# A new beginning for a hybrid attention layer, with weights cast straight into their slots and a fourth slot

## The chip, the cores and the metric

One Trainium2 chip, all 8 cores, each running the same program on its own part of the tokens, with no exchange between them. The metric is the device time of one execution in microseconds, which is that of the slowest core; lower is better. Engines are called PE (TensorE), DVE (VectorE), ACT (ScalarE), POOL (GpSimd) and SP (SyncE).

## What is computed

One encoder layer on ten sequences of 8192 tokens, 1024 features each. In short:

```
ada = silu(c) @ w_ada + b_ada;  shift, scale, gate = split(ada, 3)      # one row for each sequence
h = rms_norm(x, g_pre) * (1 + scale) + shift
qa, ka, va, za, qb, kb, vb, zb, ga, gb = split(h @ w_in)
oa = neighbourhood_attention(qa, ka, va, rpb) * silu(za)                # 8 heads, 64-wide token grid, learned bias
ob = sliding_window_attention(qb, kb, vb, sink) * silu(zb)              # 8 heads, 2 key heads, |t-s| <= 128, ALiBi
merged = sigmoid(ga) * (oa @ w_pa) + sigmoid(gb) * (ob @ w_pb)
y = x + gate * rms_norm(merged @ w_out, g_post)
```

## The kernel before

Each core has 20 blocks of 512 tokens. A block's work is written as a list of items by `work_order` (L83), and PE, ACT, DVE and POOL each walk the same list and do their share of each item, so that the list is the order on every engine. A block k has 28 steps of scores, exponential, table product and values (16 of the neighbourhood attention, 12 of the sliding window). Between the steps stand fills, which are matmul groups into one of four PSUM banks (`MM`): queries QB, gates Z, then for the block before it the groups G and P (gated projections, units H0 to H7), transposes T of the block two ahead, QA of the next block, keys KA and values VA of the block two ahead, and the output groups Y (units OUT0 and OUT1). A bank may be filled again when the engine that empties it is done (`emptied`, L434).

**Weights.** The projections use 17 units of weights (`UNITS`), each up to 1 MB in bf16. In the beginning POOL's DMA queue casts all f32 weights into a DRAM copy, `win_bf` (`conv`, L1014): KA, VA, KVB and QA first, the others in `late_convs` (L1020), which POOL issues in the midst of the norms of key block 1. The sources are slices of the weight matrices, so that a source row holds 512 values at most (in QB 64, in the H units 128), and a unit of 1 MB has 1024 rows. SP's queue loads a unit from the copy into one of three slots of `wbuf` (`load_unit`, L1097), when the unit that held the slot is finished; SP takes the units in the order of use, one after the other. The order at the end and the beginning of a block is OUT0 and OUT1 (used in turn), KVB, QB, ZA, H0. QB takes the slot of OUT0.

**The beginning.** SP issues eight small constants, the table constants and then w_ada in twelve blocks of 1 MB through three slots that lie in `hT` (L1113 to L1123). PE multiplies with w_ada as the stationary operand: 128 matmuls of 8 columns (L602), each result of 8 columns is copied by DVE (L919). Sixteen matmuls with w_ada as moving operand follow for the gate part (L611), and DVE makes the gate row (L933, L936). An f32 matmul has two records in the trace. Only then come the transposes of key block 0, the norms of key block 1 and so on, by the first two lines of the list:

```
order += norm_items(0) + four("T", 0) + norm_items(1) + four("KA", 0) + four("VA", 0) + [("KB", 0), ("VB", 0)]
order += four("T", 1) + four("KA", 1) + four("VA", 1) + [("KB", 1), ("VB", 1)] + four("QA", 0)
order.append(("tables",))
```

ACT evicts the transposes with scale and shift (L716), which needs `mod`, made of w_ada's product. `tables` makes the bias tables: ACT the exponentials (L676, L679), DVE the products TN, DN and TS (L879, L889, L894). They stand between QA and the first step of block 0.

**A norm item.** ACT squares and sums a tile of x (NS, L698), POOL makes the row scale (L1058, L1061), ACT multiplies (NC, L704). x tiles come by ACT's DMA queue in 4 KB rows. The result of a block's last group is scaled by a row scale from POOL (L1080, L1083), added to x by DVE (L987) and stored by POOL (L1089); before it POOL loads the next x tile (`load_xr`, L1037), for which it waits until the store from that buffer has landed.

Of the kernel before, what the change touches and what calls it, by code (L numbers as in the profile page):

```python
# [12 lines left out]
D_IN = 5376  # L13
# [5 lines left out]
NW = 3  # L19
# [5 lines left out]
N_CST = 2496  # L25
# [57 lines left out]
def work_order(n_tb):  # L83
    order = []
    order += norm_items(0) + four("T", 0) + norm_items(1) + four("KA", 0) + four("VA", 0) + [("KB", 0), ("VB", 0)]
    order += four("T", 1) + four("KA", 1) + four("VA", 1) + [("KB", 1), ("VB", 1)] + four("QA", 0)
    order.append(("tables",))
    order += [("X", 2, 0), ("X", 2, 1)]
    lagging = []
# [22 lines left out]
    for k in range(n_tb):  # L112
# [3 lines left out]
        hs = h_items(k - 1) if k > 0 else []  # L116
# [76 lines left out]
FILLS = ("T", "KA", "KB", "VB", "VA", "QA", "QB", "Z", "G", "P", "Y", "turn")  # L193
# [97 lines left out]
def build(n_tb):  # L291
# [18 lines left out]
    w_in = din("w_in", [D, D_IN])  # L310
    w_pa = din("w_pa", [512, D])
    w_pb = din("w_pb", [512, D])
    w_out = din("w_out", [D, D])
    sink = din("sink", [128, 8])
    rpbx = din("rpbx", [128, 4, 1024])
    cst = din("cst", [128, N_CST])
    ind = din("ind", [128, 2])
    y = nc.dram_tensor("y", [n_own * 128, D], F32, kind="ExternalOutput").ap()
    win_bf = nc.dram_tensor("win_bf", [len(UNITS), 128, 8, 512], BF16).ap()
    ggd = nc.dram_tensor("ggd", [8, D], F32).ap()  # L320
    win_r = w_in.rearrange("(kc p) c -> p kc c", p=128)
    wpa_r = w_pa.rearrange("(kc p) c -> p kc c", p=128)
    wpb_r = w_pb.rearrange("(kc p) c -> p kc c", p=128)
    wout_r = w_out.rearrange("(kc p) c -> p kc c", p=128)
# [11 lines left out]
    wbuf = sb("wbuf", [128, NW, 8, 512], BF16)  # L336
# [28 lines left out]
    idb = sb("idb", [128, 128], BF16)  # L365

# [8 lines left out]
    rp = [oT_f[:, 0, :], oT_f[:, 1, :], mT_f[:, 0, :], mT_f[:, 1, :]]  # L375
    TB_f = TN[:].rearrange("p a b c d -> p (a b c d)").bitcast(F32)
    siluT = TB_f[:, 0:64].rearrange("p (a b) -> p a b", b=8)
    adaT = TB_f[:, 64:192].rearrange("p (a b) -> p a b", b=8)
    cs = xr[:].rearrange("p a b -> p (a b)")
    c_eye, c_swd = cs[:, 0:128], cs[:, 128:512].rearrange("p (a b) -> p a b", b=128)  # L380
    c_swm, c_grid = cs[:, 512:896].rearrange("p (a b) -> p a b", b=128), cs[:, 896:2176].rearrange("p (g q) -> p g q", g=2)
    c_more = cs[:, 2176:2496].rearrange("p (n r) -> p n r", r=32)
    gate_b, gate_g, gate_row = m12[0:8, 0:2, :], th[0:8, 0:2, :], t1[0:8, :]

    d_cv = {nm: sem("d_cv_" + nm) for nm in UNITS}
    d_wb = [sem("d_wb%d" % s) for s in range(NW)]
# [4 lines left out]
    d_y = [sem("d_y%d" % j) for j in range(NXR)]  # L391
    d_ggd, d_gg = sem("d_ggd"), sem("d_gg")
# [11 lines left out]
    N_CONST = 16 * 8  # L404
    N_TAB = 12 + 12 + 3
# [28 lines left out]
    def emptied(item):  # L434
# [16 lines left out]
        if what == "G":  # L451
            return s_th, C.th[item] + 1
        if what == "P":
            return s_m, 16 * k + 2 * item[2] + item[3] + 1
# [10 lines left out]
    def pe_prog(e):  # L465
# [6 lines left out]
        def unit_of_work(item):  # L472
            j = C.unit[unit_of(item)]
            e.wait_ge(d_wb[j % NW], 16 * (j // NW + 1))
            return j % NW

        def rows(item, lhs, ws):
            bank = bank_of(item)
            for kc in range(8):
                m = e.matmul(bank[:, :], lhsT=lhs(kc), rhs=wbuf[:, ws, kc, :], start=(kc == 0), stop=(kc == 7))  # L480
            m.then_inc(s_fill, 1)

        def key_features(item, ws, c0):
            bank = bank_of(item)
            o = (item[1] % 3) * 512
            for kc in range(8):
                m = e.matmul(bank[:, :], lhsT=wbuf[:, ws, kc, c0:c0 + 128], rhs=hT[:, kc, o:o + 512],  # L487
                             start=(kc == 0), stop=(kc == 7))
            m.then_inc(s_fill, 1)

        def query_features(item, ws, c0):
# [3 lines left out]
            if k % 3 < 2:  # L495
                for kc in range(8):
                    m = e.matmul(bank[:, :], lhsT=wbuf[:, ws, kc, c0:c0 + 128], rhs=hT[:, kc, o:o + 512],  # L497
                                 start=(kc == 0), stop=(kc == 7))
            else:
                for a in (0, 256):  # L500
                    for kc in range(8):
                        m = e.matmul(bank[:, a:a + 256], lhsT=wbuf[:, ws, kc, c0:c0 + 128],  # L502
# [55 lines left out]
        def values(s):  # L558
            k, kind, x, y = s
            if kind == 0 and x == 0 and y == 0:  # L560
                e.wait_ge(s_VA, 4 * (k + 2))
                if k == 0:
                    e.wait_ge(s_memset, 3)
                    e.wait_ge(s_ggrow, 2)
# [29 lines left out]
        for blk in range(8):  # L594
            wv = wst[:, blk % 3, :].rearrange("p (a b) -> p a b", b=256)
            e.wait_ge(d_wst[blk % 3], 16 * (blk // 3 + 1))
            for j2 in range(2):
                fc = 2 * blk + j2
                if fc >= 2:
                    e.wait_ge(s_ada, fc - 1)  # L600
                for kc in range(8):
                    m = e.matmul(OB[fc % 2][:, 0:8], lhsT=wv[:, kc, j2 * 128:(j2 + 1) * 128], rhs=siluT[:, kc, :],  # L602
                                 start=(kc == 0), stop=(kc == 7))
                m.then_inc(s_adamm, 1)
        e.wait_ge(s_ada, 16)
        for g in range(4):
            half, k2 = g // 2, g % 2
            wv = wst[:, (8 + g) % 3, :].rearrange("p (a b) -> p a b", b=512)
            e.wait_ge(d_wst[(8 + g) % 3], 16 * ((8 + g) // 3 + 1))
            for kk in range(4):  # L610
                m = e.matmul(OB[half][0:8, :], lhsT=siluT[:, 4 * k2 + kk, :], rhs=wv[:, kk, :],  # L611
                             start=(k2 == 0 and kk == 0), stop=(k2 == 1 and kk == 3))
            m.then_inc(s_adamm, 1)
# [479 lines left out]
    def sp_prog(e):  # L1093
# [30 lines left out]
        for j in range(NW):  # L1124
            load_unit(j)
# [141 lines left out]
```

## Time and profile before

| | |
|---|---|
| median of 3 runs | 2780.53 us (2770.33 to 2781.55) |
| profiled execution | 2780.29 us |
| its slowest core (6), first to last instruction | 2778.4 us |
| spans of the 8 cores | 2735.8 to 2778.4 us |
| busy: PE, DVE, ACT, POOL | 2571.7, 1461.0, 1346.6, 470.1 us |
| PE busy by slices of 69.5 us | 3, 8, 6, 6, then 9 tenths (the last 7) |
| moved by DMA | 469.72 MB, 300174 packets |

The page shows PE as the engine that is busy nearly always, but for the first four slices of 69 us. A row of a group of instructions names the line, the engine, the operation, what is written from what, and how often; L numbers are those of the code above. In the DMA view the share of a queue is the time that its packets took, as a share of the 16 engines' time in that stretch; MB are those written, and a cast reads twice as many. A wait is put down to what came last.

### The profile page before, as it was taken

How to read it: one execution, taken by the hardware profiler on the slowest of the kernel's cores; microseconds unless marked ns; L12 is line 12 of the kernel's file. 1: busy time of each engine (PE TensorE's matmuls, PEld its weight loads, DVE VectorE, ACT ScalarE, POOL GpSimd, SP SyncE). 2: the span in 40 equal slices, each digit the busy share in tenths (PEclk: the TensorE clock that was granted, in tenths of full speed). 3: DMA queues.
4: the chain of work that ended last, by engine and by line, in shares of the span. 5: the costliest groups of instructions: out<-in, count | busy, mean ns of one | idle time of the engine just before them, and what ended most of it. 6: DMA issues, size and time to landing. Idle time of an engine off the chain costs nothing.

```text
span 2778.4 us, 58072 instructions; the slowest of 8 cores (2735.8 to 2778.4 us)
## 1 busy us (share of the span) xinstructions
PE 2571.7 (93%) x18924; PEld 1403.3 (51%) x19240; DVE 1461.0 (53%) x2803; ACT 1346.6 (48%) x2188; POOL 470.1 (17%) x703
## 2 busy tenths in 40 slices
PE   3866999999999999999999999999999999999997
PEld 3633455555455564555554555645555545546443
DVE  0025445556664555566554565645556565555673
ACT  1144454554554555555555554545555554555442
POOL 1041011121211111121212111111212121111122
PEclk9976899999999999999999999999999999999999
DMA  9699546463645555463645545464636454554554
GB/s 179 197 136 156 141 153 186 147 194 135 206 156 188 168 161 185 154 204 134 219 154 193 170 167 180 148 194 146 197 133 213 150 188 154 174 183 141 171 159 148
DMA packets 300174, 469.72 MB, mean 169 GB/s; under 512 B 44120, under 2 KB 244824, under 8 KB 279280
## 3 DMA queue, kind: packets, MB, share of 16 engines
q1 hardware_dynamic: 223024, 322.84, 36.0%
q0 software_dynamic: 64768, 99.10, 15.2%
q10 hardware_dynamic: 12096, 44.05, 4.6%
q8 instruction: 169, 2.77, 0.4%
q14 instruction: 117, 0.96, 0.1%
HBM read 439.18 MB, written 57.18 MB: 179 GB/s over the span
## 4 chain that ended last, share of the span: by engine, by line
PE 74%; DMA 11%; issue 6%; ACT 3%; DVE 3%; POOL 3%; SPq 1%; ACTq 0%; DVEq 0%; POOLq 0%
PE MM L497 26%; PE MM L502 12%; PE MM L652 10%; PE MM L480 9%; DMA y<-xr 6%; PE MM L487 4%; PE S L543 3%; PE OB L578 3%; DMA wbuf<-win_bf 3%; DMA hT<-w_ada 2%; PE S L550 2%; ACT PT L765 2%; PE OB L602 1%; PE MM L513 1%; POOL win_bf L1015 1%
## 5 line engine op out<-in xcount | busy, mean ns | idle before, releaser
L497 PE MATMUL MM<-hT,wbuf 128*128 128x512 bf16 x3446 | 843.2, 386 | 37.0 <-DMA wbuf<-win_bf 18.9
L765 ACT ACTIVATE PT<-S 128x1024 bf16<-128x1024 f32 (+1 forms) x560 | 539.4, 963 | 281.3 <-PE S L550 161.4
L497 PEld LDWEIGHTS MM<-hT,wbuf 128*128 128x128 bf16 x3584 | 327.6, 99 | 407.0 <-issue 100.2
L743 ACT ACTIVATE th<-MM 128x512 f32<-128x512 f32 x480 | 289.1, 602 | 470.0 <-PE MM L497 329.7
L502 PE MATMUL MM<-hT,wbuf 128*128 128x256 bf16 x3072 | 373.1, 275 | 16.8 <-DMA wbuf<-win_bf 10.6
L502 PEld LDWEIGHTS MM<-hT,wbuf 128*128 128x128 bf16 x3072 | 291.0, 99 | 72.0 <-issue 34.5
L1073 POOL TENSOR_TENSOR mT<-m 128x512 bf16<-128x512 f32 x160 | 203.6, 1272 | 649.4 <-DVE m L968 590.6
L480 PE MATMUL MM<-wbuf,mT 128*128 128x512 bf16 x1222 | 295.7, 379 | 7.5 <-POOL mT L1073 2.6
L652 PE MATMUL MM<-oT,wbuf 128*128 128x512 bf16 x1203 | 295.4, 379 | 6.3 <-issue 3.0
L802 DVE TENSOR_TENSOR PT<-PT,TS 128x1024 bf16<-128x1024 bf16 x230 | 166.0, 722 | 246.1 <-ACT PT L765 245.8
L968 DVE SCALAR_TENSOR_TENSOR m<-th,MM 128x512 f32<-128x512 f32 x320 | 214.4, 684 | 107.2 <-PE MM L652 104.9
L826 DVE TENSOR_TENSOR PT<-PT,TN 128x768 bf16<-128x768 bf16 (+1 forms) x160 | 111.3, 696 | 250.4 <-ACT PT L765 250.1
L487 PE MATMUL MM<-hT,wbuf 128*128 128x512 bf16 x819 | 199.1, 388 | 11.1 <-ACT hT L716 9.9
L480 PEld LDWEIGHTS MM<-wbuf,mT 128*128 128x128 bf16 x1280 | 114.5, 98 | 135.6 <-issue 20.4
L753 ACT ACTIVATE ysq<-MM 128x512 bf16<-128x512 f32 x160 | 95.5, 597 | 168.6 <-PE MM L480 163.9
L652 PEld LDWEIGHTS MM<-oT,wbuf 128*128 128x128 bf16 x1280 | 112.0, 98 | 125.9 <-issue 17.3
L716 ACT ACTIVATE hT<-MM,mod 128x512 bf16<-128x512 bf16 (+1 forms) x200 | 128.5, 743 | 83.5 <-PE MM L513 83.5
L480 PE MATMUL MM<-wbuf,hT 128*128 128x512 bf16 x650 | 157.4, 391 | 12.2 <-ACT KA L730 10.7
L578 PEld LDWEIGHTS OB<-VA,PT 128*128 128x128 bf16 x2560 | 123.7, 99 | 83.6 <-issue 32.1
L578 PE MATMUL OB<-VA,PT 128*128 128x65 bf16 x2560 | 136.0, 195 | 25.1 <-DVE oabS L845 12.2
L959 DVE SCALAR_TENSOR_TENSOR sz<-th,MM 128x512 bf16<-128x512 f32 x160 | 109.6, 685 | 80.1 <-ACT th L743 79.0
L822 DVE SCALAR_TENSOR_TENSOR PT<-PT,small,TN 128x768 bf16<-128x768 bf16 (+1 forms) x80 | 96.1, 1201 | 103.1 <-ACT PT L765 102.9
(86 smaller groups left out, 2518.7 us busy)
## 6 DMA issues: line engine op xcount, KB each, us to landing
wbuf<-win_bf SPq DMA_DIRECT2D x160, 1024.0 KB, 5.4
wbuf<-win_bf SPq DMA_DIRECT2D x160, 768.0 KB, 6.3
xs<-xe ACTq DMA_DIRECT2D x84, 512.0 KB, 5.1
xr<-xe POOLq DMA_DIRECT2D x80, 512.0 KB, 5.1
y<-xr POOLq DMA_DIRECT2D x80, 512.0 KB, 5.9
hT<-w_ada SPq DMA_DIRECT2D x12, 1024.0 KB, 7.1
wbuf<-win_bf SPq DMA_DIRECT2D x20, 512.0 KB, 4.4
win_bf<-w_in POOLq DMA_DIRECT2D x5, 1024.0 KB, 34.2
```

The costliest lines, as they stand in the source:

```text
L480: m = e.matmul(bank[:, :], lhsT=lhs(kc), rhs=wbuf[:, ws, kc, :], start=(kc == 0), stop=(kc == 7))
L487: m = e.matmul(bank[:, :], lhsT=wbuf[:, ws, kc, c0:c0 + 128], rhs=hT[:, kc, o:o + 512], start=(kc == 0), stop=(kc == 7))
L497: m = e.matmul(bank[:, :], lhsT=wbuf[:, ws, kc, c0:c0 + 128], rhs=hT[:, kc, o:o + 512], start=(kc == 0), stop=(kc == 7))
L502: m = e.matmul(bank[:, a:a + 256], lhsT=wbuf[:, ws, kc, c0:c0 + 128], rhs=block_tokens(k, kc, a, a + 256), start=(kc == 0), stop=(kc == 7))
L578: m = e.matmul(OB[u % 2][:, j * 65:(j + 1) * 65], lhsT=pt[:, (j % 2) * 2 + j // 2, q:q + 128], rhs=VA[:, (k + g) % 2, b, 4 * x + j, :], st ...
L652: m = e.matmul(bank[:, :], lhsT=wbuf[:, ws, pi * 4 + c, 256:384], rhs=oT[:, k % 2, pi * 4 + c, :], start=(c == 0), stop=(c == 3))
L716: e.activation(out=hT[:, kc, o + a:o + b], in_=bank[:, kc2 * 512 + a:kc2 * 512 + b], func=AF.Identity, scale=mod[:, 0, kc, s:s + 1], bias= ...
L743: e.activation(out=th[:, i % 2, :], in_=bank[:, :], func=AF.Tanh, scale=0.5).then_inc(s_th, 1)
L765: e.activation(out=pt, in_=sc, func=AF.Exp).then_inc(s_exp, 1)
L802: e.tensor_tensor(out=pt, in0=pt, in1=TS[:, y, :], op=ALU.mult).then_inc(s_p, 1)
L968: e.scalar_tensor_tensor(out=m12[:, pi, :], in0=th[:, i % 2, :], scalar=1.0, in1=bank[:, :], op0=ALU.add, op1=ALU.mult).then_inc(s_m, 1)
L1073: e.tensor_tensor(out=mT[:, fc, :], in0=m12[:, 0, :], in1=m12[:, 1, :], op=ALU.add).then_inc(s_mT, 1)
```

## The change

- **Weights.** The host lays each unit out as one array of 128 rows, each row with all 8 row chunks of the matrix (`w_unit`); a unit's row is 16 KB of f32 (12 KB for an H unit, 8 KB for KVB). `wbuf` has four slots. The first seven units (KA, VA, KVB, QA, QB, ZA, ZB) are cast by POOL's queue straight from there into their slots (`load_direct`), QB, ZA and ZB when the unit before them in the slot is finished, and SP writes them back to the DRAM copy from the slot, for later blocks. The ten others are cast DRAM to DRAM, one DMA for each, after the last of the seven. In later loads a row of an H unit is 6 KB, before it was 768 bytes.
- **w_ada** comes in eight blocks of 128 rows by 2048 columns and is the moving operand of 32 matmuls that gather in four banks; a copy by DVE and 16 small matmuls against the identity bring the result to feature rows. The gate's 1024 columns are loaded apart into eight idle buffers, and its 16 matmuls are two fills of block 0.
- **Order.** The norms of both key blocks come first, the transposes of block 0 run in the middle of w_ada's matmuls (ACT's norm of block 1 waits for them), KA of both blocks stands together, and the tables are in seven parts between the VA groups. The table constants and tables lie in other buffers.

```diff
-NW = 3
+DIRECT = ("KA", "VA", "KVB", "QA", "QB", "ZA", "ZB")
+NW = 4
...
-    order += norm_items(0) + four("T", 0) + norm_items(1) + four("KA", 0) + four("VA", 0) + [("KB", 0), ("VB", 0)]
-    order += four("T", 1) + four("KA", 1) + four("VA", 1) + [("KB", 1), ("VB", 1)] + four("QA", 0)
-    order.append(("tables",))
+    order += norm_items(0) + norm_items(1) + four("T", 0) + four("KA", 0) + four("T", 1) + four("KA", 1)
     order += [("X", 2, 0), ("X", 2, 1)]
+    va = four("VA", 0) + four("VA", 1)
+    for i in range(7):
+        order += va[i:i + 1] + [("tables", i)]
+    order += va[7:] + [("KB", 0), ("VB", 0), ("KB", 1), ("VB", 1)] + four("QA", 0)
...
-        hs = h_items(k - 1) if k > 0 else []
+        hs = h_items(k - 1) if k > 0 else [("gate", 0, 0), ("gate", 0, 1)]
...
+        for kc in range(8):
+            e.wait_ge(d_wst[kc % 3], 16 * (kc // 3 + 1))
+            for c in range(4):
+                m = e.matmul(ada_bank[c], lhsT=siluT[:, kc, :], rhs=wst[:, kc % 3, c * 512:(c + 1) * 512],
+                             start=(kc == 0), stop=(kc == 7))
+                if kc == 7 or c == 3:
+                    m.then_inc(s_adamm, 1)
+            if kc == 3:
+                e.wait_ge(s_idb, 1)
+                for q in range(4):
+                    transposes(("T", 0, q))
+        e.wait_ge(s_ada, 4)
+        for fc in range(16):
+            m = e.matmul(OB[0][:, fc * 8:(fc + 1) * 8], lhsT=ada_row[:, fc // 4, (fc % 4) * 128:(fc % 4 + 1) * 128],
+                         rhs=c_eye[0:8, 0:8], start=(fc == 0), stop=(fc == 15), skip_group_check=True)
+        m.then_inc(s_adamm, 1)
...
+            elif what == "gate":
+                if item[2] == 0:
+                    e.wait_ge(d_gst, 16 * 8)
+                bank = bank_of(item)
+                for kc in range(8):
+                    m = e.matmul(bank[0:8, :], lhsT=siluT[:, kc, :], rhs=gst[kc][:, item[2] * 512:(item[2] + 1) * 512],
+                                 start=(kc == 0), stop=(kc == 7))
+                m.then_inc(s_fill, 1)
...
+                if k == 1 and t == 0:
+                    e.wait_ge(s_fill, C.fill["T", 0, 3] + 1)
...
+        def load_direct(j):
+            nm = units[j][0]
+            if j >= NW:
+                e.wait_ge(s_fill, C.unit_end[units[j - NW]])
+                e.wait_ge(d_cv[units[j - NW][0]], 16)
+            e.dma_start(out=wbuf[:, j % NW, 0:8 * U_W[nm]], in_=w_unit[nm]).then_inc(d_wc[nm], 16)
...
+            if C.fill.get(item) in after:
+                j = after[C.fill[item]]
+                load_direct(j)
+                if j == n_direct - 1:
+                    for nm in UNITS:
+                        if nm not in DIRECT:
+                            e.dma_start(out=w_bf[nm], in_=w_unit[nm]).then_inc(d_cv[nm], 16)
...
         def load_unit(j):
             nm, k = units[j]
+            if j < n_direct:
+                e.wait_ge(d_wc[nm], 16)
+                e.dma_start(out=w_bf[nm], in_=wbuf[:, j % NW, 0:8 * U_W[nm]]).then_inc(d_cv[nm], 16)
+                return
+            e.wait_ge(s_fill, C.unit_end[units[j - NW]])
+            if j - NW < n_direct:
+                e.wait_ge(d_cv[units[j - NW][0]], 16)
+            if k <= 2:
+                e.wait_ge(d_cv[nm], 16)
+            e.dma_start(out=wbuf[:, j % NW, 0:8 * U_W[nm]], in_=w_bf[nm]).then_inc(d_wb[j % NW], 16)
...
+        for kc in range(8):
+            if kc >= 3:
+                e.wait_ge(s_adamm, kc - 2)
+            e.dma_start(out=wst[:, kc % 3, :], in_=wada_r[:, kc, 0:2048]).then_inc(d_wst[kc % 3], 16)
+        for j in range(3):
             load_unit(j)
+        e.dma_start(out=cb[:, 0:N_CB], in_=cst[:, N_CA:N_CA + N_CB]).then_inc(d_rp, 16)
         for o in range(4):
             e.dma_start(out=rp[o], in_=rpbx[:, o, :]).then_inc(d_rp, 16)
+        load_unit(3)
+        for kc in range(8):
+            e.dma_start(out=gst[kc], in_=wada_r[:, kc, 2048:3072]).then_inc(d_gst, 16)
+        e.wait_ge(s_tab, tab_end[3])
+        e.dma_start(out=gp8[:, 0, :], in_=b_gate8).then_inc(d_gp8, 16)
+        e.dma_start(out=gp8[:, 1, :], in_=g_post8).then_inc(d_gp8, 16)
```

## Rows read from the trace of the kernel before

**Rows 1.** The view of all cores: span in us, mean granted TensorE clock.

```profile
core 1: 2767.9 us, clock 0.980
...
core 6: 2778.4 us, clock 0.974
```

**Rows 2.** The chain of waits, 0 to 420 us, core 6: start, us, what.

```profile
16.21 45.81 DMA hT<-w_ada
62.26 41.11 PE OB L602 x192
...
145.22 14.30 POOL win_bf L1015 x17
```

**Rows 3.** The DMA view, 0 to 60 us: queue: packets, MB, share.

```profile
q0 software_dynamic: 4050, 3.57, 52.1%
q1 hardware_dynamic: 4441, 4.83, 34.1%
q10 hardware_dynamic: 576, 2.10, 12.2%
```

**Rows 4.** The same: casts of 140 to 260 us; SP over the span.

```profile
q0 software_dynamic: 32053, 8.58, 84.6%
...
q1 hardware_dynamic: 223024, 322.84, 36.0%
```

**Rows 5.** The timeline, 17 to 175 us: start, us, what [idle before].

```profile
17.20 1.28 ACT L685 ACT_TABLE_LOAD   x1 [17.20 <-DMA small<-ind]
...
106.44 0.14 PEld L611 LDWEIGHTS OB<-hT,TN 128*8 128x8 f32 x1 [0.72 <-issue]
...
109.23 0.09 PEld L611 LDWEIGHTS OB<-hT,TN 128*8 128x8 f32 x1 [0.34 <-issue]
...
123.38 3.46 ACT L716 ACTIVATE hT<-MM,mod 128x512 bf16<-128x512 bf16 x5
...
166.87 8.15 PE L487 MATMUL MM<-hT,wbuf 128*128 128x512 bf16 x31 [4.96 <-ACT hT L716]
```

**Rows 6.** The timeline by engine, 177 to 234 us: PE, DVE, POOL, ACT.

```profile
197.36 0.37 PE L543 MATMUL S<-QA,KA 64*128 64x192 bf16 x4 [1.16 <-ACT QA L724]
...
177.22 0.69 DVE L951 CAST VA<-MM 128x512 bf16<-128x512 f32 x1 [16.23 <-PE MM L480]
...
198.00 5.83 DVE L879 TENSOR_TENSOR TN<-oT,xr 128x768 bf16<-128x768 f32 x6 [9.59 <-ACT oT L676]
...
209.50 1.61 DVE L889 TENSOR_TENSOR DN<-mT,xr 64x384 bf16<-64x384 f32 x3
...
216.12 3.50 DVE L894 TENSOR_TENSOR TS<-TS,xr 128x1024 bf16<-128x1024 bf16 x3
...
229.95 1.72 POOL L1015 DMA_DIRECT2D win_bf<-w_out  x2 [5.10 <-issue]
...
232.72 1.15 ACT L704 ACTIVATE xn<-xs,small 128x1024 bf16<-128x1024 f32 x1 [17.26 <-POOL small L1061]
```

**Rows 7.** Block 0, two stretches: PE, PEld, DVE, ACT, POOL busy, clock, DMA.

```profile
197.00:241.00 44.00, 17.79 (x86) 6.74 (x89) 29.52 (x44) 20.32 (x44) 14.03 (x20) 0.62 1.17 158
241.00:315.00 74.00, 64.16 (x454) 31.34 (x459) 42.42 (x95) 39.94 (x56) 1.48 (x4) 0.76 0.91 147
```

**Rows 8.** Waits, 340 to 2778 us (us, times, longest), two timeline rows.

```profile
POOL xr L1041 <- DMA y<-xr: 281.3, 51, 10.7
...
PE MM L497 <- DMA wbuf<-win_bf: 18.9, 12, 2.4
...
PE OB L578 <- DVE oabS L845: 12.2, 4, 4.0
...
PE MM L502 <- DMA wbuf<-win_bf: 10.6, 6, 2.5
...
575.44 1.67 PE L497 MATMUL MM<-hT,wbuf 128*128 128x512 bf16 x7 [1.82 <-DMA wbuf<-win_bf]
...
960.65 2.80 PE L497 MATMUL MM<-hT,wbuf 128*128 128x512 bf16 x7 [2.31 <-DMA wbuf<-win_bf]
```

More of the change, by code:

```diff
@@ L403, in build, with weights @@
     s_ssy, s_sy, s_ry, s_t1, s_xo = (sem(n) for n in ("ssy", "sy", "ry", "t1", "xo"))
-    N_CONST = 16 * 8
-    N_TAB = 12 + 12 + 3
+    N_CONST = 16 * 6
+    tab_end = [6, 12, 18, 24, 25, 26, 27]
+    units = sorted(C.unit, key=C.unit.get)
+    direct = [j for j, (nm, k) in enumerate(units) if nm in DIRECT and nm not in [u[0] for u in units[:j]]]
+    n_direct = len(direct)
+    assert direct == list(range(n_direct))
+    def weights(ws, nm):
+        return wbuf[:, ws, 0:8 * U_W[nm]].rearrange("p (a b) -> p a b", a=8)
     def col(c, b=0):
@@ L452, in emptied @@
             return s_th, C.th[item] + 1
+        if what == "gate":
+            return s_ggrow, item[2] + 1
         if what == "P":
@@ L473, in unit_of_work, with rows, key_features @@
             j = C.unit[unit_of(item)]
-            e.wait_ge(d_wb[j % NW], 16 * (j // NW + 1))
-            return j % NW
-        def rows(item, lhs, ws):
+            if j < n_direct:
+                e.wait_ge(d_wc[units[j][0]], 16)
+            else:
+                e.wait_ge(d_wb[j % NW], 16 * sum(i % NW == j % NW for i in range(n_direct, j + 1)))
+            return weights(j % NW, units[j][0])
+        def rows(item, lhs, w):
             bank = bank_of(item)
             for kc in range(8):
-                m = e.matmul(bank[:, :], lhsT=lhs(kc), rhs=wbuf[:, ws, kc, :], start=(kc == 0), stop=(kc == 7))
+                m = e.matmul(bank[:, :], lhsT=lhs(kc), rhs=w[:, kc, :], start=(kc == 0), stop=(kc == 7))
             m.then_inc(s_fill, 1)
-        def key_features(item, ws, c0):
+        def key_features(item, w, c0):
             bank = bank_of(item)
@@ L593, in pe_prog @@
         e.wait_ge(s_silu, 3)
[L594 to L613, printed above, removed]
-        e.wait_ge(s_idb, 1)
+        for kc in range(8):
[14 more added lines that the diff above has]
+        m.then_inc(s_adamm, 1)
         for item in order:
@@ L766, in act_prog @@
             elif what == "tables":
-                tables()
+                tables(k)
     def dve_prog(e):
@@ L1093, in sp_prog @@
     def sp_prog(e):
-        units = sorted(C.unit, key=C.unit.get)
-        first = set()
         def load_unit(j):
             nm, k = units[j]
-            if j >= NW:
-                e.wait_ge(s_fill, C.unit_end[units[j - NW]])
-            if nm not in first:
-                first.add(nm)
-                e.wait_ge(d_cv[nm], 16 * (8 if nm == "QB" else 4 if nm[0] == "H" else 1))
-            w = U_W[nm]
-            e.dma_start(out=wbuf[:, j % NW, :, 0:w], in_=win_bf[UI[nm], :, :, 0:w]).then_inc(d_wb[j % NW], 16)
@@ L1216, in prep_inputs @@
     }
+    for nm in UNITS:
+        common["w_" + nm] = np.ascontiguousarray(chunks(unit[nm]).reshape(128, -1))
     in_maps = []
```

258 lines of the change are left out of this document (117 added, 141 removed).

## The prediction

> **What bounds the kernel now.** The times per core come first: the slowest core spans 2778.4 us, its neighbour 2767.9 [rows 1]. The profiled execution took 2780.3 us, 1.9 us more than that span, and the median of the three runs is 2780.5, so a sum made against the trace carries over unchanged. A measurement of this kernel can tell a difference of about 0.5%, 14 us.
>
> The chain of waits shows where the beginning goes [rows 2]: until 62 us the wait for w_ada, then 41 us of TensorE multiplying by w_ada, and from 145 us POOL issuing casts. From 315 us (the first scores of block 1) TensorE is busy nearly all the time, so there only a TensorE wait that disappears is worth anything. The change therefore has two terms: the beginning up to block 1, and the weight waits after it. Nothing else in blocks 1 to 19 changes its arithmetic.
>
> **The beginning.** *Loads.* In the first 60 us the cast queue used 52.1% of the 16 DMA engines for 3.57 MB written: 31 us of all engines, 8.8 us for each MB. The SP queue took 4.2 us for each MB, the ACT queue 3.5 [rows 3]. The same four casts remain (3.67 MB written), only with 8 KB rows. No row shows a cast with such rows. Nearest is 8.8 us/MB, so 32 us; the bounds are 26 us (its 7.3 MB read, at ACT's 3.5) and 43 us (the 84.6% of 120 us for 8.58 MB that the later casts took [rows 4]). Ahead of the last w_ada block lie further: 8.4 MB of w_ada, now in 8 KB rows, at 3.4 us/MB, the ACT queue's price, 28 us (bounds 26, the 3.1 of SP's whole queue [rows 4], and 35); six x tiles, of which two land before the casts begin, 7 us net; constants and the first table part, 2 us; and 5 us before the casts run. Sum: the last w_ada block lands at about 76 us (65 to 92). Order within the sum does not matter, since the engines are full throughout. The small constants, which let ACT start at 17.2 us now [rows 5], will sit between long cast rows and come at some 30 us; the loads cover that.
>
> *w_ada on TensorE.* The 256 records of L602 go. In their place stand 32 f32 matmuls of 512 columns. The gate matmuls of L611 are the same kind and have two records each: a record took 0.86 us at the 1.2 GHz level and 0.43 at 2.4 [rows 5]. One block is thus 4 x 2 x 0.43 = 3.4 us and runs under the next load; only the last shows, with 0.6 us of latency 4 us. Then one copy (0.7), 16 small matmuls that put the features on partitions (32 records; L602's cost 41.11/192 = 0.21 each, half of that at the high clock; 5 us), and short DVE operations 1.5 us. mod is ready at 87 us. The transposes of block 0 and the norms of block 1 were done under the loads. ACT's eight evictions take 5.5 us (three of them before the row of five, 3.46 [rows 5]), to 93 us, against 126.8 now.
>
> *Keys.* KA of block 0 (9 us, as it starts at the low clock), four transposes (2), ACT's evictions in front of KA of block 1 (5), that KA (8.15 us for 31 records [rows 5]): 117.5 us, against 175.0 now. The block 1 norms and the wait for its x tiles have left the path.
>
> *Values and tables.* The tables move in front of the scores. DVE needs twice 5.83 for TN (six products each), four times 1.61 for DN, 3.50 for TS, and 0.69 for each of eight VA evictions [rows 6]: 27 us. TensorE has four banks and so follows DVE; its VA work is covered but for the first tile (2 us), and the last VB follows the last eviction (2 us). So KB and VB end 31 us after KA, QA takes 8 and its eviction 1: the first scores come at 157.5 us, against 197.4 [rows 6].
>
> *Block 0.* It takes 118 us now. The tables hold it, and then ACT waits 17.26 us for POOL, which issues casts until 231.7 us [rows 6]. In the new kernel POOL has 128 long rows for each unit in place of more than a thousand short ones, and issues them under QA, so I cost this stall at nothing; its cover is QA's 8 us. From 241 us on the block runs smoothly for 74 us. Before that lie 17.8 us of TensorE work in 44 [rows 7]. The gate part adds 2 x 8 x 2 x 0.43 = 13.8 us [rows 5]; its loads and the three small DVE operations are hidden. 74 + 17.8 + 13.8 = 105.6 us, and block 1 starts at 263 us, against 315: 52 us. This core's granted clock was 0.76 there; a core with the full clock, such as core 1, gains some 57. I take 55.
>
> *Casts of the other units.* 8.4 MB in units used after block 0, 74 us at 8.8, 99 at the price of [rows 4]: issued at 145 us, done by 220 to 245 us, and H0 is wanted at about 275. x tiles and unit loads share with them as now, and the fourth slot gives the units one unit more of lead. SP's queue now also waits for a direct load before it writes it back; behind that stand tables (wanted at 118 us) and gate weights (wanted at 185), both loaded by 100.
>
> **The fourth slot.** After 340 us TensorE waits for weights 18.9 + 10.6 us in 18 places [rows 8], one in each block from 2 on, always at QB: its load may only start when OUT0 is finished, and only OUT1 and the short KVB unit cover it. With four slots it starts after VA. All 18 waits should go, 29 us here. Part returns: in the same stretch DVE is late, because POOL, which gives it the row scale, waits for stores (281 us in 51 places), and TensorE already waits 12.2 us for that [rows 8]. I take a quarter off (22) and add 3 for the clock: after one such wait of 2.31 us the next seven records took 2.80 us, after another of 1.82 us they took 1.67 [rows 8]. 25 us; bounds 10 (most comes back) and 40 (every drop goes too). H units in 6 KB rows cost the DMA engines no more than in 768 B rows and are not waited for: nothing.
>
> Sum: 2780.3 - 55 - 25 = 2700 us.
>
> A page of the Trainium skill speaks against the w_ada edit. First the row: TensorE began the gate matmuls at 0.86 us a record and was at 0.43 later in the same burst [rows 5]. "TensorE: Matmul & The Clock Gate", section "HAM oscillation — how this bites in real kernels", says that a matmul burst shorter than the load wait behind it runs cold every time. The trace agrees for the single burst; as a forecast this is rival 2 below.
>
> Another page would make the loads cheaper. "DMA: Bandwidth & Descriptors", section "Where 436 GB/s comes from", has about 358 GB/s for each core as the HBM side's limit; by that, as an estimate, the 19.3 MB read ahead of the end of w_ada need 54 us, it would land at 59 in place of 76, and the sum would be 2683.
>
> **The rivals.**
> 1. *The long rows load faster* (0.13). For: ACT's 4 KB rows move a MB in 3.5 us, the casts' short rows need 8.8 [rows 3]. Against: a cast reads twice what it writes, which explains most of the ratio. Casts at 26 us, w_ada at 26, and as much again in block 0's sharing: 20 to 25 us more, 2677.
> 2. *The start stays slow* (0.15). w_ada comes in pieces, TensorE stays at 1.2 GHz, and a block then costs 6.9 us, twice the load's 3.5: 8 x 6.9 = 55 us after the casts end, mod at about 108 instead of 87; or the casts cost 43 us. Against: a TensorE behind its loads doesn't pause, and then the clock rises. 20 to 30 us given back: 2725.
> 3. *The weight wait only changes its name* (0.13). DVE's lateness takes its place at the block starts. For: waits of 12.2 us there already. Against: most blocks show only the weight wait. Gain 55 + 5: 2720.
> 4. *Slower* (0.03). A store of y has 4 KB rows and now shares with H rows of 6 KB instead of 768 B. If that lengthens each store so that POOL, then DVE, then TensorE is late in every block, the price is that of the largest waits now, 5 us a block. It decides from 4.3 us a block on (80/18.5); 19 blocks x 5 = 95 us: 2795. Against: stores share with 8 KB rows already, where POOL waits.
> 5. *The change doesn't do what it says* (0.03): SP waits in order, so a late cast or GG store holds every unit behind it in block 1, and the beginning's gain is gone by block 2. 2755 to 2775.
>
> **How the numbers follow.** My forecast, 2700, has 0.53; its own range, with cast and clock bounds, is 2685 to 2715. The range goes down to rival 1 and a full 40 us from the slot, 2668, and up past rivals 2 and 3, 2735. Faster by over 0.5%: everything but rival 4 and half of rival 5, 0.95; within 0.5% 0.02; slower 0.03.
>
> **What would show it.** Right: the last w_ada block lands near 76 us, L716's first row stands near 88, the first scores near 157, block 1 starts near 260; no wait of TensorE for the weight buffer after that, blocks from 2 on shorter by 1 to 2 us. The steps are wrong if casts take more than 43 us of all engines; if f32 matmul records of 0.86 us run to the last block (rival 2); if ACT still waits for POOL in block 0; if the wait for the attention output at the block starts grows by what the weight wait loses (rival 3). The forecast as a whole is wrong if block 1 starts after 290 us.

## The result, and the profile after

The changed kernel takes 2764.9 us (median of 8 runs, 2752.0 to 3108.5), against 2781.7 for the kernel before beside it; the ratio is 0.9935, with a 95% interval of 0.9913 to 0.9957. That is 18 us faster where 80 were forecast, and outside the range of 2668 to 2735. The profiled execution took 2764.2 us; its slowest core, 7, spans 2762.5. (Some executions of most kernels here were slower by some per cent, at a lower granted clock on one half of the chip; the ratios leave them out, and the times of the experiments are compared by these ratios.)

The timeline of core 7 in the changed kernel shows the beginning (start, us, engine, line and tiles, [idle before <-releaser]):

```profile
33.02 1.28 ACT L706 ACT_TABLE_LOAD   x1 [33.02 <-DMA small<-ind]
...
37.20 3.57 PE L612 MATMUL S<-hT,siluT 128*8 128x512 f32 x4 [37.20 <-DMA hT<-w_ada]
40.57 2.17 PE L612 MATMUL OB<-hT,siluT 128*8 128x512 f32 x4
42.58 1.88 PE L612 MATMUL S<-hT,siluT 128*8 128x512 f32 x4
...
50.35 1.88 PE L612 MATMUL S<-hT,siluT 128*8 128x512 f32 x4 [0.74 <-DMA hT<-w_ada]
...
63.71 1.88 PE L612 MATMUL S<-hT,siluT 128*8 128x512 f32 x4 [0.91 <-DMA hT<-w_ada]
...
67.25 1.88 PE L612 MATMUL S<-hT,siluT 128*8 128x512 f32 x4
...
71.78 3.77 PE L622 MATMUL OB<-oabN,TN 8*128 8x8 f32 x32 [0.93 <-DVE TN L939]
...
81.85 5.46 ACT L738 ACTIVATE hT<-MM,mod 128x512 bf16<-128x512 bf16 x8
...
153.22 0.34 PE L558 MATMUL S<-QA,KA 64*128 64x192 bf16 x4 [1.01 <-ACT QA L746]
```

The last block of w_ada landed at 67.1, mod was there before 81.85, and the first scores stand at 153.2 us, where [rows 6] had 197.4. Four records took 3.57 us once and 1.88 from the third group on: TensorE reached the 2.4 GHz level in its first batch of eight records. It kept that level: its only waits for a later block were 0.74 and 0.91 us.

Block 0 comes next, on the same core:

```profile
193.34 1.06 ACT L721 ACTIVATE xn<-xs 128x1024 bf16<-128x1024 f32 x1 [20.32 <-DMA xs<-xe]
...
219.60 1.06 ACT L721 ACTIVATE xn<-xs 128x1024 bf16<-128x1024 f32 x1 [11.91 <-DMA xs<-xe]
```
```profile
195.82 0.50 PE L558 MATMUL S<-QA,KA 64*128 64x192 bf16 x4 [13.46 <-ACT PT L785]
...
196.80 5.10 PE L635 MATMUL MM<-xr,siluT 128*8 128x512 f32 x6
...
221.81 0.61 PE L558 MATMUL S<-QA,KA 64*128 64x256 bf16 x4 [13.21 <-ACT PT L785]
```

ScalarE stands twice at a norm whose x tile has not landed. Behind the norm in its queue lies the exponential of scores that are long ready, so the score bank stays taken and TensorE stops for 13.5 and 13.2 us. The six gate records after the first stop took 0.85 us each, the low level. The DMA view of core 0, 146 to 270 us (queue: packets, MB, share; then issues, count, KB each, median us to landing) shows what the tiles share the queues with:

```profile
q0 software_dynamic: 963, 10.77, 68.7%
q1 hardware_dynamic: 1296, 8.82, 21.5%
q10 hardware_dynamic: 576, 2.10, 6.8%
...
bf_H<-w_H POOLq DMA_DIRECT2D x8, 768.0 KB, 51.0
xs<-xe ACTq DMA_DIRECT2D x4, 512.0 KB, 42.4
...
wbuf<-bf_KA SPq DMA_DIRECT2D x1, 1024.0 KB, 90.1
```

For the later blocks, this is the view of waits of core 7, 340 to 2778 us (us, times, longest), beside [rows 8]:

```profile
POOL xr L1048 <- DMA y<-xr: 291.7, 51, 12.8
...
ACT xn L727 <- POOL small L1067: 120.7, 17, 9.7
...
PE MM L512 <- ACT QB L749: 34.8, 10, 5.4
...
PE MM L517 <- ACT QB L749: 22.0, 6, 6.2
```

The same waits of core 6 in the kernel before:

```profile
ACT xn L704 <- POOL small L1061: 74.4, 17, 8.5
...
PE MM L497 <- ACT QB L727: 5.0, 5, 2.4
...
PE MM L502 <- ACT QB L727: 4.4, 2, 2.9
```

The weight waits of [rows 8] are gone, and TensorE waits 56.8 us for ScalarE's eviction of QB, where it waited 9.4. One instance, at the beginning of block 9, in the timeline:

```profile
1315.28 0.60 POOL L1048 DMA_DIRECT2D xr<-xe  x1 [10.81 <-DMA y<-xr]
...
1316.83 0.56 POOL L1067 TENSOR_TENSOR small<-small 128x1 f32<-128x1 f32 x1
1317.49 1.15 ACT L727 ACTIVATE xn<-xs,small 128x1024 bf16<-128x1024 f32 x1 [8.02 <-POOL small L1067]
...
1319.02 0.59 ACT L749 ACTIVATE QB<-MM 128x512 bf16<-128x512 f32 x1
...
1319.27 3.57 PE L512 MATMUL MM<-hT,wbuf 128*128 128x512 bf16 x8 [4.64 <-ACT QB L749]
```
```profile
1316.00:1320.00 4.00, 0.73 (x2) 0.28 (x3) 0.00 (x0) 2.51 (x4) 1.17 (x3) 0.72 0.82 247
1320.00:1325.00 5.00, 5.00 (x17) 1.49 (x15) 2.82 (x6) 3.02 (x5) 0.00 (x0) 0.54 0.45 137
```

Read it upwards from TensorE. It wants a bank that holds a QB feature. ScalarE would evict it, but stands in front at the norm of tile 0, whose scale is GpSimd's to compute. GpSimd is in order too, and sits at a load of xr: slot (i+2) mod 3 is the one whose store it issued one tile ago, and it waits 10.8 us for that store to land. The load is for the next block's output, wanted some 100 us later, but the scale stands behind it. The two rows from the view of windows (PE, PEld, DVE, ACT, POOL busy, granted clock, DMA share, GB/s) show the second price: after the stop the clock is at 0.54, and eight records take 3.57 us instead of the 1.90 of those before the stop.

From the timelines of all eight cores I took the first score record of every block. Medians of the cores, in us, with those of the experiments below; "waits" are the rows of the view of waits from 424 to 2560 us, median of the cores. In the two rows768 runs the copies of H and KVB have short rows. Each line is one profiled execution. In blocks 2 to 18 its cores lie 31 to 56 us apart where GpSimd waits for y, and 3 to 17 us where it doesn't, so of the first kind a difference of less than some 10 us is not told from scatter.

```
kernel               first   block 0  block 1  block 2  blocks   waits:  GpSimd   ScalarE   TensorE  TensorE
                     scores                    starts   2 to 18          for y    for scale for QB   for weights
before               196.9    110.8    122.6    430.2   2139.2           239       71        11       22
after                153.2    122.2    122.6    397.4   2159.9           245      104        41        0
e_before_nw4         195.3    116.1    122.6    435.4   2132.7           238       90        19        0
e_after_nw3          148.1    134.6    122.6    405.9   2160.4           247       83        27       21
e_after_rows768      153.4     89.8    145.9    391.2   2129.1           222       82        23        0
e_after_pad          155.2     90.5    136.9    381.9   2168.2           247      108        45        0
e_before_lateload    197.7    112.5    122.6    434.6   2113.8             1        0         0       19
e_late_nw3           148.7    137.1    122.6    408.1   2113.0             2        0         0       19
e_after_lateload     154.5    122.5    122.6    399.7   2090.8             2        0         0        0
e_late_rows768       152.9     89.5    143.3    382.6   2093.8            2        2         0        0
e_late_pad           155.3     90.8    134.0    379.4   2092.9             2        2         0        0
e_late_pad_row       153.9     90.2    125.4    369.7   2092.6            1        2         0        0
```

So the start of block 2 came 33 us forward, and blocks 2 to 18 gave 21 back. That leaves 12 us on the median core; the 18 us of the ratio belong to the slowest core of each execution.

### The profile page after: what moved, and what is told of

The parts are those of the page before. It is cut to its first block, busy times and chain, and to the rows that moved or that the text cites. A ratio compares the mean times of both kernels' runs of the same rounds, so it can differ in the third digit from the quotient of the medians.

```text
span 2762.5 us, 58038 instructions; the slowest of 8 cores (2715.5 to 2762.5 us)
## 1 busy us (share of the span) xinstructions
PE 2574.4 (93%) x19080; PEld 1355.8 (49%) x19080; DVE 1458.8 (53%) x2791; ACT 1347.8 (49%) x2188; POOL 439.9 (16%) x672
## 4 chain that ended last, share of the span: by engine, by line
PE 74%; DMA 15%; issue 4%; ACT 2%; POOL 2%; DVE 2%; another core or an unknown queue 1%; SPq 0%; ACTq 0%; POOLq 0%; DVEq 0%
PE MM L512 26%; DMA y<-xr 11%; PE MM L517 11%; PE MM L671 10%; PE MM L495 9%; PE MM L502 6%; PE S L558 3%; PE OB L593 3%; PE S L565 2%; DMA xs<-xe 2%; PE OB L604 1%; PE MM L528 1%; PE MM L538 1%; DMA small<-ind 1%; POOL xr L1048 1%
## 5 line engine op out<-in xcount | busy, mean ns | idle before, releaser
L512 PE MATMUL MM<-hT,wbuf 128*128 128x512 bf16 x3584 | 864.5, 386 | 37.1 <-ACT QB L749 34.8
L517 PE MATMUL MM<-hT,wbuf 128*128 128x256 bf16 x3072 | 376.9, 277 | 23.8 <-ACT QB L749 22.0
L671 PE MATMUL MM<-oT,wbuf 128*128 128x512 bf16 x1280 | 309.9, 380 | 0.0
L495 PE MATMUL MM<-wbuf,mT 128*128 128x512 bf16 x1280 | 302.1, 380 | 2.6 <-POOL mT L1073 2.6
L502 PE MATMUL MM<-hT,wbuf 128*128 128x512 bf16 x840 | 204.6, 389 | 22.7 <-ACT hT L738 16.7
L727 ACT ACTIVATE xn<-xs,small 128x1024 bf16<-128x1024 f32 x84 | 96.7, 1152 | 130.1 <-POOL small L1067 130.1
L558 PE MATMUL S<-QA,KA 64*128 64x192 bf16 (+1 forms) x1280 | 119.4, 266 | 29.3 <-ACT PT L785 28.3
```

The lines of the kernel that those rows point to most:

```text
L495: m = e.matmul(bank[:, :], lhsT=lhs(kc), rhs=w[:, kc, :], start=(kc == 0), stop=(kc == 7))
L502: m = e.matmul(bank[:, :], lhsT=w[:, kc, c0:c0 + 128], rhs=hT[:, kc, o:o + 512], start=(kc == 0), stop=(kc == 7))
L512: m = e.matmul(bank[:, :], lhsT=w[:, kc, c0:c0 + 128], rhs=hT[:, kc, o:o + 512], start=(kc == 0), stop=(kc == 7))
L517: m = e.matmul(bank[:, a:a + 256], lhsT=w[:, kc, c0:c0 + 128], rhs=block_tokens(k, kc, a, a + 256), start=(kc == 0), stop=(kc == 7))
L558: m = e.matmul(S[:, c:c + 64 * (hi - lo)], lhsT=KA[hf * 64:(hf + 1) * 64, (k + g) % 2, 2 * x + hp, b * 128:(b + 1) * 128], rhs=QA[hf * 64: ...
L671: m = e.matmul(bank[:, :], lhsT=w[:, pi * 4 + c, 256:384], rhs=oT[:, k % 2, pi * 4 + c, :], start=(c == 0), stop=(c == 3))
```

## The experiments

**The stores behind the late norms.** In `e_after_lateload` the loads for the next block leave the stores:

```diff
             elif what == "P" and item[3] == 1:
...
+                if fc in (2, 4, 6):
+                    load_xr(4 * k + fc // 2 - 1)
...
             elif what == "res":
...
-                load_xr(i + 2)
                 e.wait_ge(s_xo, i + 1)
                 e.dma_start(out=y[i * 128:(i + 1) * 128, :], in_=xr[:, xi, :]).then_inc(d_y[xi], 16)
+                if item[2] == 1:
+                    load_xr(i + 2)
             elif what == "gate" and item[2] == 1:
                 e.wait_ge(s_ggrow, 2)
-                load_xr(0)
-                load_xr(1)
```

> The changed kernel with one thing moved: at the end of a block GpSimd no longer asks for the next block's input tiles between its stores. Only the fourth tile is loaded there; the first three are loaded in the next block, after its mT sums 2, 4 and 6. Theory A (GpSimd's wait for the landing of a store, 270 us in 46 waits on core 7, holds up the scale of the next norm, with it ScalarE, with it the eviction of QB, with it TensorE): the waits of GpSimd for y fall from 270 to under 90 us, ScalarE's waits for the scale (121 us) to under 80, TensorE's waits for the evictions of QB at L512 and L517 (34.8 and 22.0 us on core 7) to under 20 together, and the whole gets 20 to 50 us shorter, ratio to the kernel before 0.976 to 0.987. Rival B (ScalarE is late by its own work, and the store's landing lies beside it): under 8 us, ratio 0.991 to 0.997.

Ratio to the kernel before 0.9632 (0.9609 to 0.9654): 3% better than the changed kernel, some 83 us, more than theory A gave. Its waits on core 7, 340 to 2778 us:

```profile
ACT xn L727 <- POOL small L1067: 1.8, 2, 1.5
```

This row stood at 120.7 us. No wait for QB is left on TensorE, and the clock of all cores is 0.982 to 0.985 (0.971 to 0.982 in the changed kernel). Blocks 2 to 18 take 2090.8 us, 123.0 each, close to the 122.6 of block 1. The 69 us are more than the 41 us of waits for QB: on the median core the idle time between TensorE's instructions in these blocks falls from 61 to 5 us, and its busy time from 2103 to 2087, since the mean granted clock there rises from 0.991 to 1.000. I had sized the gain from the waits alone. The other 14 us of the 83 are the slowest core's: the spans of the eight cores lay 47 us apart, and now lie 12 apart.

The same move in the old kernel, with three slots:

> The old kernel with the same move of GpSimd's input loads as e_after_lateload. Theory A (the hold-up behind the stores was there before the change too, and is worth the 2.2 us by which its blocks after block 1 stand above the 122.6 us of block 1): 19 blocks come down to 122.6 to 123.5 each, 30 to 50 us in all, ratio 0.982 to 0.989. Then the two moves are worth more together than apart only by what the changed kernel lost in its later blocks. Rival B (with three slots the waits for weights take the place of the waits for ScalarE): under 15 us, ratio 0.995 or more.

0.9871 (0.9840 to 0.9902), a ratio in theory A's range. But blocks 2 to 18 lose 25 us and come down to 124.3 us each, not to 123.5 or less, as the waits for weights stay. The hold-up was there before the change; what remains above the floor of 2091 is 23 us, and the waits for weights are 19.

**The fourth slot**, three times: in the old kernel, in the changed one, and in the changed one without the stores' hold-up. Each edit is the constant NW.

> The old kernel with four weight slots and nothing else. Theory A (the time that TensorE waited for weights is spent waiting for ScalarE's evictions once the weights are there): waits for weights fall from about 30 us to under 6 on core 6, waits for QB's evictions rise by 15 us or more, ratio 0.997 to 1.003. Rival B (the slot pays by itself, and the changed kernel's later blocks are slow by something else, as the 6 KB rows of its loads): 15 to 30 us faster, ratio 0.989 to 0.995.

0.9966 (0.9946 to 0.9986): 9 us, 6 of them in blocks 2 to 18. The waits for weights go (22 to 0), those for QB rise (11 to 19), and ScalarE's for the scale rise from 71 to 90. Theory A has the direction of each. The rise for QB was to be 15 us or more and is 8 on the median core (on core 6, 9.4 to 23.8), and the ratio lies just below its range: a part of the time comes back, and not all.

> The changed kernel with three weight slots in place of four. Theory A (the fourth slot takes away TensorE's waits for weights, and the same time comes back as waits for ScalarE's evictions): within 8 us of the changed kernel, ratio to the kernel before 0.991 to 0.997; waits for weights back to 20 to 40 us on a core, waits for QB's evictions down from 57 to under 35 us. Theory B (the larger loads that the fourth slot lets start at a block's beginning lengthen the stores and hold the kernel up): faster than the changed kernel by 15 us or more, ratio under 0.989. Theory C, as predicted: the fourth slot is worth 25 us, so this is 15 to 35 us slower than the changed kernel, ratio 0.999 to 1.006.

0.9989 (0.9967 to 1.0012), 15 us slower than the changed kernel. By the total that is the lower end of theory C, by the place it isn't: blocks 2 to 18 are the same to 0.5 us (2160.4 and 2159.9), as theory A has it. What the traces show of the loss is block 0, 134.6 us against 122.2; as the first scores come 5 us earlier, block 2 starts 8.5 us later, and the two profiled executions differ by 8.3 us. The rest of the 15 is not located. One row of core 0's timeline shows what the fourth slot did in block 0: QA's load is issued at 180.5 in place of 161.1, when its slot is free, and lands at 257.0, behind the casts.

```profile
257.25 3.57 PE L512 MATMUL MM<-hT,wbuf 128*128 128x512 bf16 x8 [25.60 <-DMA wbuf<-bf_QA]
```

> e_after_lateload with three weight slots in place of four. As the prediction had it, once nothing else stands in the way the fourth slot is worth TensorE's waits for weights, 20 to 30 us in blocks 2 to 19: ratio to the kernel before 0.971 to 0.976, waits for weights 20 to 30 us on a core. Rival (with the stores out of the way the queues are freer and the weights come in time in three slots as well): under 8 us above e_after_lateload, ratio 0.963 to 0.966. Block 0 is a second place where it may lose, as e_after_nw3 did (141.8 us against 122.4).

0.9791 (0.9763 to 0.9818) against 0.9632. Blocks 2 to 18 take 22.2 us more, and core 0 shows what for (waits, 340 to 2778 us):

```profile
PE MM L512 <- DMA wbuf<-bf_QB: 9.9, 10, 2.0
PE MM L517 <- DMA wbuf<-bf_QB: 8.7, 6, 2.2
```

The ratio lies above the range that I gave. Block 0 loses 14.6 us too, of which 8 are left at the start of block 2, and the slowest core loses more than the median one. So the fourth slot is worth 22 us in blocks 2 to 18 if ScalarE is on time, and 0 (changed kernel) or 6 (old) if it isn't; these last two are within the scatter of the cores.

**The rows of H.** With four slots and the same code from block 2 on, the old kernel took 2132.7 us there and the new one 2159.9. What differs is the layout of the copies of H and KVB. `e_after_rows768` gives them their old rows:

```diff
-    w_bf = {nm: nc.dram_tensor("bf_" + nm, [128, 8 * U_W[nm]], BF16).ap() for nm in UNITS}
+    w_bf = {nm: nc.dram_tensor("bf_" + nm, [128, 8, 512], BF16).ap()[:, :, 0:U_W[nm]] for nm in UNITS}
```

with casts, stores and loads shaped to it.

> The changed kernel with the DRAM copies of H and of KVB laid out as in the old kernel: rows of 768 and 512 bytes, for the casts, the stores and the loads of these nine units; the other units as they are. Theory A (the longer rows of the H loads lengthen the landing of y's stores, and with it GpSimd's wait for them, which is why blocks 2 to 19 got longer by 1 to 3 us each): the blocks after block 1 fall from 127.8 to about 125 on core 0, GpSimd's wait for y falls by 20 us or more, 30 to 50 us off blocks 2 to 19; ratio 0.975 to 0.985 unless block 0 and 1 lose by the short rows of the casts. Rival B (the rows of H and KVB make no difference there): the later blocks stay at 127 to 129 us, ratio 0.985 to 0.997, the low end if block 0 gains by the shorter rows of the casts as in e_after_pad.

0.9791 (0.9762 to 0.9821). Blocks 2 to 18 fall by 31 us to 2129.1, those of `e_before_nw4` within 4 us. GpSimd's waits for y fall by 22 us, ScalarE's for the scale by 22, TensorE's for QB by 18. Theory A holds in these sums (core 0's blocks fall from 127.7 to 126.4 only, the median core's from 127.1 to 125.2). In the medians of the DMA view it doesn't show: on core 7, 424 to 2514 us, the loads of H landed after 5.4 us with long rows and 6.8 with short ones, the stores of y after 6.1 and 6.3.

```profile
wbuf<-bf_H SPq DMA_DIRECT2D x133, 768.0 KB, 5.4
y<-xr POOLq DMA_DIRECT2D x64, 512.0 KB, 6.1
```
```profile
wbuf<-bf_H SPq DMA_DIRECT2D x132, 768.0 KB, 6.8
y<-xr POOLq DMA_DIRECT2D x64, 512.0 KB, 6.3
```

The first pair is the changed kernel, the second `e_after_rows768`. It shows when the stores are sorted by their place in the block. GpSimd's load ahead of the fourth store waits for the third one to land, with the first loads of H beside it. This is the third store's landing time (mean over the blocks; median and range of the cores) and GpSimd's wait behind it, 424 to 2560 us:

```
kernel               rows of H   third store lands after     GpSimd's wait for it
before               768 B       8.3 us (8.0 to 8.9)         124 us
e_before_nw4         768 B       8.1 us (7.7 to 8.4)         120 us
e_after_rows768      768 B       8.3 us (7.7 to 8.8)         123 us
after                6 KB        9.8 us (9.3 to 10.1)        143 us
e_after_nw3          6 KB        9.9 us (9.7 to 10.4)        148 us
e_after_pad          6 KB        9.6 us (9.3 to 11.0)        141 us
```

The ranges don't overlap. The other three stores of a block land alike to 0.3 us in the changed kernel and in `e_after_rows768`, and the 20 us by which this one wait differs are nearly all of the 22. That the long rows take turns from the store's 4 KB rows is the likely reason, and argued.

Block 0 falls here too, to 89.8 us, with x tiles that land after 18.7 us (core 0), and block 1 rises to 145.9. The next experiments are on these.

> e_after_lateload with the 768 and 512 byte rows of e_after_rows768. There the rows took 31 us off blocks 2 to 18 (2160 to 2129, median of the cores). Theory A (the rows acted only through the landing of the stores that GpSimd waited for): with that wait gone they make no difference there, blocks 2 to 18 stay at 2089 to 2096 us, and the ratio to the kernel before moves only by what blocks 0 and 1 together gain (6 us in e_after_rows768): 0.958 to 0.964. Rival B (the rows load the queues in themselves): blocks 2 to 18 change by 10 us or more, up or down.

0.9599 (0.9577 to 0.9621), blocks 2 to 18 at 2093.8 against 2090.8: theory A. Without a wait behind the stores, the row length makes no difference there. The start of block 2 comes 17 us earlier, not 6.

**Block 0.** The casts from DRAM to DRAM could merge rows of several partitions, and did: the trace's packet records have 24 and 32 KB a row and took 3.4 and 4.4 us each (medians over the cores). `e_after_pad` keeps the partitions apart:

```diff
-    w_bf = {nm: nc.dram_tensor("bf_" + nm, [128, 8 * U_W[nm]], BF16).ap() for nm in UNITS}
+    w_bf = {nm: nc.dram_tensor("bf_" + nm, [128, 8 * U_W[nm] + 64], BF16).ap()[:, 0:8 * U_W[nm]] for nm in UNITS}
```

> The changed kernel, with each partition's row of the bf16 copies in DRAM padded by 128 bytes, so that the ten casts from DRAM to DRAM can't be merged over partitions: rows of 6144 and 8192 bytes in place of 24576 and 32768; the loads from the copies keep their rows. Theory A (block 0 is held up because an x tile's 4 KB rows take turns with single rows of 3.1 to 4.6 us): the tile issued near 160 us lands 10 us or more earlier than 193, block 0 falls from 121.8 to 104 to 113 us, the rest of the run is unchanged, ratio to the kernel before 0.988 to 0.991 (8 to 16 us under the changed kernel). Rival B (it is the 9 MB in all that fill the queues, whatever their rows): block 0 stays at 118 to 124, ratio 0.992 to 0.995.

0.9887 (0.9847 to 0.9926), in theory A's range. But block 0 takes 90.5 us (13 us under that range), and the rest changes too: block 1 takes 136.9 in place of 122.6, and blocks 2 to 18 take 8 us more, which is within the scatter of the cores. The start of block 2 gains 15.5 us. The DMA view of core 0, 146 to 247 us:

```profile
q0 software_dynamic: 1325, 7.56, 61.5%
q1 hardware_dynamic: 1182, 8.11, 29.0%
q10 hardware_dynamic: 576, 2.10, 8.2%
...
xs<-xe ACTq DMA_DIRECT2D x4, 512.0 KB, 20.9
...
wbuf<-bf_KA SPq DMA_DIRECT2D x1, 1024.0 KB, 43.6
```

The same four x tiles land in 20.9 us where they took 42.4, and KA's load in half the time, while the queues move as many bytes each us (176 KB). The casts pay for it: those of H land after 64.7 us where they took 51.0. Rival B is out, as the bytes are the same. So is the padding as such, for `e_after_rows768` has none and rows of 768 bytes, and its tiles land after 18.7 us. It is the length of the rows beside it that a small row has to let pass. The Trainium skill, "DMA: Bandwidth & Descriptors", section "Queues, rings and completion order", says that each engine serves its queues in turn, a whole packet at a time. The trace agrees (42.4 to 20.9 us).

> e_after_lateload with the padded copies of e_after_pad. If the two causes are apart and add up: the start of block 2 comes 10 to 16 us earlier than in e_after_lateload (402.6 on core 0), the later blocks stay at 122.6 to 124, ratio 0.957 to 0.960. Rival (what block 0 gains, block 1 gives back in waiting for the copies of H, of which the casts have to be done): within 4 us of e_after_lateload, ratio 0.962 to 0.965.

0.9574 (0.9550 to 0.9599). The causes add up: block 2 starts 20 us earlier (the medians; on core 0 23), above what I gave, and blocks 2 to 18 stay. What block 1 gives back is in SyncE's queue on core 3:

```profile
231.23 0.67 SPq L1145 DMA_DIRECT2D ggd<-oT  x1
253.37 0.33 SPq L1147 DMA_DIRECT2D GG<-ggd  x1
253.86 47.81 SPq L1117 DMA_DIRECT2D wbuf<-bf_H  x8
```
```profile
274.33 3.57 PE L512 MATMUL MM<-hT,wbuf 128*128 128x512 bf16 x8 [10.84 <-DMA wbuf<-bf_H]
```

SyncE waits 22 us for the gate row's store to land, with H0's load behind it. `e_late_pad_row` takes it out of the way:

```diff
             elif what == "T":
                 q = item[2]
...
+                if k == 2 and q == 0:
+                    e.wait_ge(s_ggrow, 3)
+                    e.dma_start(out=ggd, in_=gp8[:, 0, :]).then_inc(d_ggd, 16)
...
-            if nm == "H0" and k % 4 == 0:
+            if nm == ("H0" if k else "OUT0") and k % 4 == 0:
                 if k > 0:
                     e.wait_ge(s_t1, 8 * k)
                 else:
-                    e.wait_ge(s_ggrow, 3)
-                    e.dma_start(out=ggd, in_=gp8[:, 0, :]).then_inc(d_ggd, 16)
                     e.wait_ge(d_ggd, 16)
```

> e_late_pad with the gate row taken out of SyncE's queue ahead of H: its store to DRAM goes out on ScalarE's queue at the first T of block 0, and SyncE waits for it only ahead of the first load of OUT0. Theory A (block 1 is long because the load of H0 stands behind the store of the gate row, issued 231.2 and landed 253.4 on core 3): block 1 falls from 134.0 (median) to 123 to 126 us, the rest unchanged, ratio to the kernel before 0.952 to 0.956. Rival B (the loads of H wait for the casts, or for the crowded queues, in any case): block 1 stays at 130 or more, ratio 0.956 to 0.959.

0.9539 (0.9518 to 0.9561), block 1 at 125.4 us. On core 3 H's loads begin at 240.56, and TensorE waits:

```profile
269.23 1.89 PE L512 MATMUL MM<-hT,wbuf 128*128 128x512 bf16 x8 [1.52 <-DMA wbuf<-bf_H]
```

So theory A holds, in block 1 and in the ratio. This is the best version found: 4.0% under the changed kernel (0.9539/0.9935), 4.6% under the old one.

## Why the prediction was wrong

It missed by 65 us. Three terms hold nearly all of that: block 0's stall, costed at nothing (17 us); the fourth slot, 6 us in blocks 2 to 18 of the old kernel where 25 were forecast (19); and the rows of H, costed at nothing (27).

- **The beginning up to the first scores: right to 4 us, in part by errors that cancel.** 153.2 us against 157.5 forecast; constants 33 against 30, the last w_ada block 67 against 76 (the terms as listed add to 74), KA of block 1 done at 113.4 against 117.5. The loads took 9 us less than summed, and the steps behind them gave 5 back. Rival 2 did not come true: the records ran at 0.47 us from the third group on. The Trainium skill's rule beside it ("TensorE: Matmul & The Clock Gate", section "HAM oscillation — how this bites in real kernels") is for bursts shorter than the load wait behind them. The trace neither bears it out nor refutes it: the waits between the batches were 0.74 and 0.91 us, shorter than the batches. The burst of [rows 5] had 0.57 us of idle time ahead of it, so it was no instance of the rule either.
- **"Block 0 ... I cost this stall at nothing", with "x tiles and unit loads share with them as now": wrong**, 122 us where 105.6 were forecast. The stall at GpSimd's issue did go. I noted that the casts' rows would be long and priced them by their share of the engines, which was right enough (68.7% of 124 us for 10.77 MB, 7.9 us/MB against 8.8). I didn't ask what a small row pays that takes turns with them, nor that without the padding of the old copies the rows would run on over partitions. The 20.3 and 11.9 us of ScalarE at the x tiles are the result, and `e_after_pad` and `e_after_rows768` show it. They also show that 105.6 was no floor: the 74 us that I took to run "smoothly" had TensorE busy for 64.16 at a clock of 0.76 [rows 7], and the block needs 90, gate part included. So 105.6 would have been too high without the stall.
- **"The fourth slot ... Part returns ... I take a quarter off": wrong in the size, right in where.** All weight waits went, as forecast. But the slot gained 6 us in blocks 2 to 18 of the old kernel and 0 in the new one, where 25 were forecast. The path is GpSimd's that I named ("POOL ... waits for stores"), and rival 3 stands on it; but I followed it to DVE and the attention output (7.5 to 3.7 us, it shrank), and it goes over ScalarE to QB's bank. The row "ACT xn <-POOL small" was there in the view of waits before the change: 71 us, median of the cores. With that chain cut, the slot pays 22 us. The size was right for a kernel in which nothing else is late at the same place.
- **"H units in 6 KB rows ... nothing": wrong**, 27 to 31 us in blocks 2 to 18. The third store of each block lands 1.5 us later, and GpSimd waits for it. This is the mechanism of rival 4, at a third of its price and through ScalarE instead of DVE. I gave it 0.03 since GpSimd waits where 8 KB rows already run; the H loads run there too, beside the third store.
- **The clock.** "add 3 for the clock" had the sign right for waits that go. For those that came it is a cost: behind the stop at 1319 us the clock stood at 0.54.

Rival 5 (SyncE held by the gate row) was true in kind. It hid behind the slow block 0, and came out at 10 us once that was mended.

What stays open is why the 6 KB rows delay the third store: the time is measured, the taking of turns in the queues is argued. Open too is why the slowest core loses more than the median one.

## What to carry to other kernels

When a wait is to be removed, look at who else is late at the same place, and follow an in-order engine's wait through every engine that it serves: here a prefetch that nobody needed for 100 us stood ahead of a scale that ScalarE, and behind it TensorE, needed at once, and moving it was worth more than four times the whole change. Cost a long DMA row by what the shortest rows beside it lose, and not by its share of the engines alone; a copy made contiguous can merge rows that padding had kept apart. A stall costed at nothing needs the row that covers it, and so does a stretch that is called smooth.

## What the runs showed of the hardware

- A cast of one DRAM tensor into another with nothing between the partitions moved in rows of 24 and 32 KB (3.4 and 4.4 us each on an engine); 128 bytes of padding for each partition brought them to 6 and 8 KB and halved the landing time of x tiles (42.4 to 20.9 us) and of KA's weights (90.1 to 43.6) on the other queues, at nearly the same share of the engines for the casts (68.7 and 61.5%).
- Stores in 4 KB rows that landed after 8.1 to 8.3 us beside loads in 768 byte rows took 9.6 to 9.9 us beside loads in 6 KB rows.
- f32 matmuls of 512 columns behind loads reached the high clock within the first batch, and gaps of 0.74 and 0.91 us between batches didn't take it away; a gap of 4.64 us in dense bf16 work did (0.54 in the 5 us after it).
- Once TensorE waited for neither weights nor QB's bank, blocks 2 to 18 of all eight cores agreed to 3 us in 2091, and the spread of the cores' spans fell from 47 us to 12.
